# First retention head: ScalarE copies two quarters of h, and VectorE takes its splits in another order

**Trace summary.** The page is one execution under the profiler, slowest core; times in us unless marked ns, Lnnn a source line. Parts: engine busy times, 40 slices in busy tenths (PEclk is TensorE's granted clock), DMA queues, the critical chain, the costliest instruction groups (busy, mean ns, idle before and its releaser), DMA issues. The chain is left out here.

```text
span 1352.6 us, 19465 instructions
## 1 busy us (share of the span) xinstructions
PE 1330.8 (98%) x8041; PEld 1184.0 (88%) x8041; DVE 900.2 (67%) x952; ACT 556.5 (41%) x684; POOL 91.0 (7%) x132
## 2 busy tenths in 40 slices
PE   8889999999999999999999999999999999999998
PEld 5778888888889999999888989898788999998886
DVE  6867777683348788887233666667578888874343
ACT  5444434343434444444222455356254344343231
POOL 3000000000011000000000212221120000000000
PEclk9989999999999999999999999999999999999999
DMA  7162414227434333324224122213233233323221
GB/s 244 42 214 70 156 54 141 71 65 262 156 109 126 109 108 97 110 79 127 92 93 141 32 86 94 90 57 127 91 94 125 79 110 94 110 61 127 93 94 63
DMA packets 100913, 145.05 MB, mean 107 GB/s; under 512 B 3644, under 2 KB 77628, under 8 KB 100838
## 3 DMA queue, kind: packets, MB, share of 16 engines
q1 hardware_dynamic: 90672, 136.66, 31.0%
q10 hardware_dynamic: 10166, 7.32, 1.7%
HBM read 137.65 MB, written 8.41 MB: 108 GB/s over the span
## 5 line engine op out<-in xcount | busy, mean ns | idle before, releaser
L1254 DVE TENSOR_TENSOR w_lo<-raw,w_hi 128x2048 fp32r<-128x2048 f32 (+1 forms) x69 | 143.1, 2074 | 203.2 <-ACT w_hi L815 169.0
L1878 PE MATMUL ps<-h_hi,w_hi 128*128 128x256 f32 (+1 forms) x688 | 224.8, 327 | 0.0
L1880 PE MATMUL ps<-h_hi,w_lo 128*128 128x256 f32 (+1 forms) x688 | 223.8, 325 | 0.0
L1879 PE MATMUL ps<-h_lo,w_hi 128*128 128x256 f32 (+1 forms) x688 | 223.7, 325 | 0.0
L1878 PE MATMUL ps<-w_hi,act_hi 128*128 128x512 f32 x536 | 210.3, 392 | 5.0 <-issue 3.9
L1879 PE MATMUL ps<-w_lo,act_hi 128*128 128x512 f32 x536 | 209.2, 390 | 0.0
L1880 PE MATMUL ps<-w_hi,act_lo 128*128 128x512 f32 x536 | 209.2, 390 | 0.0
L815 ACT ACTIVATE w_hi<-raw 128x2048 fp32r<-128x2048 f32 x44 | 84.2, 1913 | 175.4 <-PE ps L1880 171.8
L1878 PEld LDWEIGHTS ps<-h_hi,w_hi 128*128 128x128 f32 x688 | 130.9, 190 | 10.8
L1880 PEld LDWEIGHTS ps<-h_hi,w_lo 128*128 128x128 f32 x688 | 130.9, 190 | 10.7
L1879 PEld LDWEIGHTS ps<-h_lo,w_hi 128*128 128x128 f32 x688 | 130.9, 190 | 10.4
(11 more groups left out here) (267 smaller groups left out, 2956.2 us busy)
## 6 DMA issues: line engine op xcount, KB each, us to landing
raw<-in_ffn_w_down SPq DMA_DIRECT2D x22, 1024.0 KB, 5.1
x<-in_ret_w_in SPq DMA_DIRECT2D x13, 1024.0 KB, 5.1
raw<-in_ffn_w_up SPq DMA_DIRECT2D x24, 512.0 KB, 4.7
raw<-in_ffn_w_gate SPq DMA_DIRECT2D x24, 512.0 KB, 3.9
raw<-in_ret_w_in SPq DMA_DIRECT2D x10, 1024.0 KB, 5.2
raw<-in_ret_w_out SPq DMA_DIRECT2D x8, 1024.0 KB, 5.2
raw<-in_diff_w_in SPq DMA_DIRECT2D x8, 1024.0 KB, 5.7
tmp<-in_ffn_w_gate SPq DMA_DIRECT2D x12, 512.0 KB, 4.0
```

Source lines behind the costliest of these rows:

```text
L1254: nc.vector.tensor_tensor(out_ap, whole, high.bitcast(F32), ALU.subtract).then_inc(done, 1)
L1878: nc.tensor.matmul(out_ap, a_hi, b_hi, start=start, stop=False, skip_group_check=shared)
L1879: nc.tensor.matmul(out_ap, a_hi, b_lo, start=False, stop=False, skip_group_check=shared)
L1880: return nc.tensor.matmul(out_ap, a_lo, b_hi, start=False, stop=stop, skip_group_check=shared)
```

**Old kernel.**

| what | before |
|---|---|
| median time | 1353.34 us |
| profiled execution | 1354.48 us |
| span of the profile | 1352.6 us |
| TensorE busy | 1330.8 us (98%) |
| VectorE busy | 900.2 us (67%) |
| ScalarE busy | 556.5 us (41%) |
| GpSimd busy | 91.0 us (7%) |

**Reference program.**

```python
def rmsnorm(x, g):
    y = x * lax.rsqrt(jnp.mean(x * x, axis=-1, keepdims=True) + RMS_EPS)
    return y * g

def retention_mixer(h, w_in, w_out):          # h = rmsnorm(x, g[0]), 512 x 1024
    proj = h @ w_in                           # 1024 x 6144: q, k (4 heads x 256), v, gate (4 heads x 512)
    q, k, v, gate = jnp.split(proj, [...], axis=-1)
    q = rotary(q, pos)
    k = rotary(k, pos) * (RET_DK ** -0.5)
    ...
    def step(state, inp):                     # chunks of 128 rows
        inner = jnp.einsum('bhnd,bhmd->bhnm', qc, kc) * decay_mask[None]
        out = jnp.einsum('bhnm,bhme->bhne', inner, vc)
        ...
    y = rms_unit(y).reshape(B, S, H * RET_DV) * jax.nn.silu(gate)
    return y @ w_out
```

**Change tried.** GpSimd's two sums that rebuilt the quarters A11 and A12 of h from their high and low parts are gone; ScalarE copies the two tiles of rows straight from the transposes in PSUM instead (`whole_row`), the first ahead of the third row's squares, the second ahead of the copy of B11's second tile, and the third and fourth transposes now wait for these copies, since they overwrite the banks. On VectorE, T3 is summed right behind T1 and no longer behind T2's split, and q's low part is taken ahead of T2's. Behind u2, the first head takes u4, first decay, low S4, low B22, T4's sum, the v rows, low T4, second decay, c22 and the low scores, in place of low S4, first decay, T4's sum, second decay, u4, low B22, low scores, v rows, low T4, c22. ScalarE's high copy of the scores moves behind T4's. The loads of cos/sin and decay are issued behind K's high copy in place of behind Q's. The other heads keep their order.

```diff
--- before.py
+++ after.py
@@ -97,7 +97,7 @@
     (h, f) for h in range(1, RET_HEADS) for f in ("Q", "K", "B11", "B12", "B22", "B21")]
 RET_RAW = [dict(B11=0, B21=1, Q=2, K=3, B12=2, B22=3), dict(Q=0, K=2, B11=3, B12=1, B22=0, B21=2),
            dict(Q=3, K=1, B11=0, B12=2, B22=3, B21=1), dict(Q=0, K=2, B11=3, B12=1, B22=0, B21=2)]
-RET_SUMS = Order([(0, f) for f in ("T1", "T2", "T3", "T4")]
+RET_SUMS = Order([(0, f) for f in ("T1", "T3", "T2", "T4")]
                  + [(h, f) for h in range(1, RET_HEADS) for f in ("T1", "T2", "T4", "T3")])
 RET_S_SUMS = Order((0, f) for f in ("S1", "S3", "S2", "S4"))
 RET_S = Order((0, f) for f in ("S1", "S2", "S3", "S4"))
@@ -764,10 +764,6 @@
 
             for t in range(ST):
                 pre(0, t)
-            pool.wait_ge(h_split, 2)
-            for f in ("A11", "A12"):
-                hi, lo = left(f)
-                nc.gpsimd.tensor_tensor(ret_left_sum(f), hi.bitcast(F32), lo.bitcast(F32), ALU.add).then_inc(a_whole, 1)
             for h in range(RET_HEADS):
                 pool.wait_ge(ret_ssq, ST * h + ST)
                 rsqrt(ssq[:, 8:12], ret_ms, h + 1, rstd[:, 8:12], ret_rstd, ST)
@@ -992,6 +988,13 @@
                                      ACT.Copy).then_inc(done, 1)
             act.wait_ge(ret_in[0], 16)
             nc.scalar.activation(w_hi[0][:, HALF:UNIT], ret_raw(0, "B11")[:, HALF:UNIT], ACT.Copy).then_inc(w_hi_made, 1)
+            def whole_row(t):
+
+                act.wait_ge(h_split, t + 1)
+                a1 = ret_early[:, 0:2, :].rearrange("p a (k n) -> p (a k) n", k=4)
+                nc.scalar.activation(a1[:, :, t * P:(t + 1) * P], turned_rows(0, t), ACT.Copy).then_inc(a_whole, 1)
+
+            whole_row(0)
             pre_square(0, 2)
             pre_high(0, 1)
 
@@ -1066,13 +1069,12 @@
             unit_high(0, "B21")
             pre_square(0, 3)
             copy_first(0, 0)
+            whole_row(1)
             copy_first(0, 1)
             pre_high(0, 2)
             unit_high(0, "Q")
             act.dma_start(lam_tile, spread(A["diff_lambda"][0][0], 4 * DIFF_DH)).then_inc(lam_in, 16)
             act.dma_start(subg[:, 0:1], A["diff_subln"].rearrange("a (d b) -> (a d) b", b=1)).then_inc(lam_in, 16)
-            act.dma_start(cs[:], A["cos_sin"]).then_inc(cs_in, 16)
-            act.dma_start(decay[:], A["decay"][:, 0:S]).then_inc(decay_in, 16)
             pre_high(0, 3)
             act.wait_ge(h_split, ST)
             for t in range(2):
@@ -1081,6 +1083,8 @@
             act.wait_ge(bias_cp, 1)
             act.dma_start(bias_rows, tmp[0:DIFF_HEADS, 1, 0:640]).then_inc(bias_stored, 16)
             unit_high(0, "K")
+            act.dma_start(cs[:], A["cos_sin"]).then_inc(cs_in, 16)
+            act.dma_start(decay[:], A["decay"][:, 0:S]).then_inc(decay_in, 16)
             act.wait_ge(lam_sum, 2)
             nc.scalar.activation(lam[:, 2:4], lam[:, 0:2], ACT.Exp).then_inc(lam_exp, 1)
             ret_left_high("S1")
@@ -1105,9 +1109,14 @@
                     unit_high(h, "B21")
                     unit_high(h, "T3")
                 unit_high(h, "B22")
-                inner_high(h)
-                v_rows_high(h, 0)
-                unit_high(h, "T4")
+                if h:
+                    inner_high(h)
+                    v_rows_high(h, 0)
+                    unit_high(h, "T4")
+                else:
+                    v_rows_high(h, 0)
+                    unit_high(h, "T4")
+                    inner_high(h)
                 gate_silu(h, 1)
                 if last:
                     prep(RETO_U, 0, used=RETO_U - 2)
@@ -1547,7 +1556,7 @@
                                                        ret_left_sum("A22")[:, :, at], ALU.add)
                     made.then_inc(s_made, 1)
                 elif f == "S3":
-                    dve.wait_ge(a_whole, 1)
+                    dve.wait_ge(a_whole, 2)
                     for t in range(2):
                         at = slice(t * P, (t + 1) * P)
                         made = nc.vector.tensor_tensor(ret_left_sum("S3")[:, :, at], ret_left_sum("A11")[:, :, at],
@@ -1675,15 +1684,15 @@
             dve.wait_ge(lam_made, 2)
             nc.vector.tensor_scalar(lam[:, 5:6], lam[:, 4:5], -LAMBDA_INIT, None, ALU.add).then_inc(lam_made, 1)
             ret_t(0, "T1")
+            ret_t(0, "T3")
             unit_low(0, "T1")
             dve.wait_ge(bias_stored, 16)
             dve.wait_ge(cs_in, 16)
             rotate(0, 0)
             ret_t(0, "T2")
             ret_left_low("S2")
+            qk_low(0, 0)
             unit_low(0, "T2")
-            qk_low(0, 0)
-            ret_t(0, "T3")
             rotate(0, 1)
             ret_left_low("S3")
             qk_low(0, 1)
@@ -1703,16 +1712,25 @@
                     ret_u2(h)
                 else:
                     ret_u2(h)
+                    ret_u4(h)
+                    inner_decay(h, 0)
                     ret_left_low("S4")
-                    inner_decay(h, 0)
+                    unit_low(h, "B22")
                     ret_t(h, "T4")
-                inner_decay(h, 1)
-                ret_u4(h)
-                unit_low(h, "B22")
-                inner_low(h)
-                v_rows_low(h, 0)
-                unit_low(h, "T4")
-                ret_c22(h)
+                    v_rows_low(h, 0)
+                    unit_low(h, "T4")
+                    inner_decay(h, 1)
+                if h:
+                    inner_decay(h, 1)
+                    ret_u4(h)
+                    unit_low(h, "B22")
+                    inner_low(h)
+                    v_rows_low(h, 0)
+                    unit_low(h, "T4")
+                    ret_c22(h)
+                else:
+                    ret_c22(h)
+                    inner_low(h)
                 if last:
                     prep(RETO_U, 0)
                     a_low(0, 0, 0)
@@ -1919,6 +1937,7 @@
                 pe.wait_ge(pre_scaled, ST * c + t + 1)
                 if c == 0 and t >= 2:
                     pe.wait_ge(h_split, t - 1)
+                    pe.wait_ge(a_whole, t - 1)
                 rows = turned_rows(c, t)
                 for k in range(KT):
                     mm = nc.tensor.transpose(rows[:, k, :], scaled_row(c, t)[:, k * P:(k + 1) * P], ident[:])
```

**After the run.** The edit saved 0.54% of the run time.

| what | before | after |
|---|---|---|
| median time | 1353.97 us | 1346.61 us (1345.39 to 1347.47) |
| ratio | | 0.9946, 95% interval 0.9930 to 0.9961 |
| span of the profiled execution | 1352.6 us | 1345.1 us |
| TensorE busy | 1330.8 us | 1328.4 us (99%) |
| GpSimd busy | 91.0 us | 85.3 us |

The account below looks back on a forecast made before the run. TensorE was taken to bound the kernel, with VectorE setting its three stops in the first head. 12.9 us won less 3.5 given back made 9.4, taken as 8.5 for clock risk: 1344.8 us, between 1341.5 and 1350.

Parts of the forecast that it names:

- k's low part is ready when the scores of the first head are due: First head, ahead of the scores: TensorE's stop of 3.66 us and 2.6 us of half clock behind it go.
- the third weight sum: VectorE, first head: T3's sum, 2.29 us in front of k's rotation, moves to where VectorE waited 2 us for ScalarE.
- GpSimd's sums slowed VectorE: First head: Q's low part took 4.05 us while GpSimd was adding, against 2.28 us for the same shape later.
- these 1.11 us ahead of Q: First head: without GpSimd's sums the last low part of h comes about 1.8 us earlier and TensorE's 1.11 us stop goes.
- K's landing: Loads of the first head: K should land earlier, as cos/sin and decay no longer share its DMA time; no size given.
- the stop of 3.90 us ahead of B22: First head: B22's low part no longer stands behind T4's sum and the last scores, so 3.90 and 1.6 us go.
- T4's product waiting for c22: First head, given back: c22 comes behind T4's high copy, T4's low part and second decay; wait of about 1.5 us.
- the next head's Q waiting for c12: After the first head, given back: table load, silu, Q's high and low parts and c12 follow c22; about 2 us.
- an allowance for the clock: New waits may drop the clock once more, so the gain was taken as 8.5 us instead of 9.4 us.

**Why the prediction was right, and where its sum was off.**

**Main cause.** The kernel became 7.4 us faster (1353.97 to 1346.61 us) because k's low part is ready when the scores of the first head are due. That removes a stop of TensorE of 3.66 us and about 2.7 us of half clock behind it (the 18 score matmuls took 5.77 us before, 3.09 us after). What does most of it is VectorE's early order, which is two moves: the third weight sum, 2.29 us, went from in front of k's rotation into the 2.04 us in which VectorE waited for ScalarE's copy of the first sum, and q's low part, 1.22 us, into the 0.91 us in which it waited for the copy of the second. With this order alone the stops ahead of the second sum's product and the scores came to 0.69 us, and the kernel took 1347.39 us, 6.0 us below the kernel before (1353.35 us). With everything else changed and this order taken back it took 1349.18 us, 4.3 us below the kernel before (1353.51 us), and the scores waited 2.53 us again. The two gains overlap and don't add to 7.4 us, since the copies and the later loads shorten the same wait for k's low part. What each of the two moves is worth by itself was not measured; the prediction named only the first.

**That GpSimd's sums slowed VectorE** was right: Q's low part took 4.05 us beside them and 2.29 us without. GpSimd's two sums ran from 22.17 to 26.89 us; the low part started at 25.00 and ended at 29.05, about 2.2 us behind GpSimd's end, nearly its own full length. The Trainium skill's page "SBUF — State Buffer", section "Who interferes with whom", states that a VectorE instruction with two SBUF inputs contends with a GpSimd instruction that reads SBUF, and that the order of issue decides which of the two is blocked; the trace agrees, with the 2.2 us.

**That these 1.11 us ahead of Q would be won** was only half right. The stop went, but with ScalarE's copies in place of GpSimd's sums and nothing else changed the kernel took 1354.07 us, no gain: ScalarE then waited 3.83 us for K to land, VectorE 3.26 us behind it, and TensorE spent its early start in stops of 1.82 and 3.77 us. K's landing set that chain. With the cos/sin and decay loads moved behind K as well, K's high copy started at 31.16 in place of 33.04 us and the kernel took 1350.77 us, 2.6 us below the kernel before. The prediction named both effects but put the 1.11 us down as a gain of its own. The Trainium skill's page "DMA: Bandwidth & Descriptors", section "Issuing engines are not separate DMA queues", says that transfers started by different engines run on the same DMA engines and interleave. The trace agrees: K's load was issued by SyncE and the two others by ScalarE, and K landed later with them in flight, by the two starts above.

**That the late order (u4 and B22's low part ahead of T4's sum and the last scores) would take away the stop of 3.90 us ahead of B22** was right, and so was where it would come back: T4's product waiting for c22, and the next head's Q waiting for c12 behind a table load, a silu and two splits. This is the term that was mis-sized. The prediction took 1.5 and 2 us for the two stops, 0.9 us as an allowance for the clock; they measured 1.94 and 2.12 us, and the next Q's 48 matmuls took 12.64 us from start to end in place of 10.88, so 1.8 us went to half clock: 5.8 us given back, in place of 4.4. That is all that the order had taken away (3.90 us and 1.7 us of clock): the changed kernel with the late order alone taken back took 1345.71 us, no more than the changed one. The half clock is the larger part of the miss, and it did not always follow: with VectorE's early order taken back instead, stops of 1.09 and 2.12 us at the same places brought none in the one execution profiled. With the second decay and c22 moved ahead of T4's low part, the stops fell to 1.05 and 0.44 us, the half clock went, and the kernel took 1342.36 us.

**The sum.** Taken away by the traces: 1.11 + 3.66 + 2.7 + 3.90 + 1.7 = 13.1 us, against 12.9 forecast; given back 5.8 us, against 4.4. That leaves 7.3 us, and 7.4 us were measured (7.0 us without the 2737.83 us execution in the time before); the forecast was 8.5. The 1.11 us count here because no later stop took them back in the changed kernel. The time of 1346.61 us lies in the range, 1.8 us above the 1344.8 forecast; 0.6 us less had it been reckoned from the 1353.97 us that the kernel before took beside it in place of the earlier 1353.34.

**What to carry to other kernels.**

When the bound engine stands still, look along the chain of the engine that feeds it for a wait, and for an independent operation further down that fits into it: 2.29 us of work moved into a wait of 2.04 us and 1.22 us into one of 0.91 us were together worth 6.0 us here, since the stop that they shortened also cost clock. When an operation is pulled forward, list what is thereby pushed back and which consumer waits for it; one such order here earned nothing until the last scores' decay and the sum that frees the next product's banks were pulled forward with it (4.25 us). And a faster step gains nothing where the next link of the chain is a load: ScalarE's copies alone were worth 0, with the cos/sin and decay loads moved behind K 2.6 us.

**What the runs showed of the hardware.**

Granted clock can fall behind shorter stops than the 3.66 and 3.90 us of the kernel before. With the third weight sum and q's low part put back in their old places it was 0.58 just behind a stop of 2.53 us; in the changed kernel it fell to 0.50 behind stops of 1.94 and 2.12 us that lay 8 us apart. The length of the last stop alone does not tell: the same stop of 2.12 us, 8 us behind one of 1.09 us, left it at 1.00, and so did one of 1.82 us with the copies alone. Stops of 1.05 and 0.44 us in the kernel with the second decay and c22 pulled forward left it at 1.00 too. The same stop of 1.7 us for `k_lo`, later in the kernel, was followed by a lower clock (0.94 from 770 to 800 us) in one trace of eight. How soon the first products run at 0.39 us a matmul also differs between executions, while the granted clock reads 1.00: Q started at 28.05 us in one and at 29.64 us in another, of two kernels that do the same up to there.
